# A decoder trunk on one core: norms at the sublayer boundary taken by halves, their sums moved to VectorE, no filler

## The chip, the core and the metric

The kernel runs on one core of one Trainium2 chip. TensorE (PE) multiplies; ScalarE (ACT), VectorE (DVE) and GpSimd (POOL) work beside it; each engine takes its instructions in the order written and waits on semaphores. SyncE (SP) issues most DMAs. The metric is the device time of one execution in microseconds: 1083.14 us, the median of 3 runs from 1082.77 to 1083.49.

## The reference

Two layers, each a macaron: a half-step SwiGLU FFN, a token mixer (native sparse attention, NSA, in the first layer; forgetting attention, FoX, in the second), another half-step FFN. That makes six sublayers. Each is wrapped in two RMS norms, and what this case is about is the seam between them:

```python
def rms_norm(x, g):
    y = xf * lax.rsqrt(jnp.mean(xf * xf, axis=-1, keepdims=True) + RMS_EPS)
    return (y * g)
...
    y = swiglu(rms_norm(h, g[0]), w_gate, w_up, w_down)
    h = h + 0.5 * rms_norm(y, g[1])
    u = rms_norm(h, g[2])
```

The input is 256 tokens by 1024 features, float32. For an FFN the factor 0.5 is folded into the norm of y: the mean of squares is multiplied by 4 ahead of the power -0.5.

## The kernel before

**Products.** The 256 tokens are two tiles (t = 0, 1) of 128. Weights come in units of 128 x 2048 float32 (1 MB), through a ring of three slots: `raw` is loaded by SyncE, ScalarE copies it to `whi` (a rounded part), VectorE subtracts to get `wlo` (the rest). Every product is three matmuls, hi*hi, hi*lo and lo*hi (`split_mm`). Activations are split the same way into `xhi`/`xlo` or `hhi`/`hlo`. `w_hi`, `w_lo` and `unit_done` count units converted and used; SyncE loads unit u after `w_lo` has reached u - 2.

**The end of a sublayer.** `close_sublayer` (L1002) multiplies the last two units, first all of tile 0 (then `y_ready`), then all of tile 1 (`unit_done`). The output y of a tile is two PSUM banks of 512 columns. Within a unit PE goes through k = 0, 1 and for each through both banks.

**The seam.** For each tile t: ScalarE squares y with the sum (`square`, L452; `sumsq`), GpSimd scales it to a mean (L347) and raises it to -0.5 (L349, `rstd_ready`), VectorE multiplies y by the post gain (`gain_output`, L663), then adds it times rstd to the residual `res` in two halves of 512 columns (`add_output`, L672; `res_half`, `res_ready`). ScalarE squares the new residual by halves (L466, L468); GpSimd makes the mean of the halves in two instructions (L343, L347) and the power (L349); VectorE normalises with the pre gain in two halves (`norm_input`, L683); PE transposes each half (L1023); ScalarE writes xhi (L478), VectorE xlo (L691).

**The start of a sublayer.** `open_sublayer` (L1032) first issues 7 small matmuls whose result nobody reads (`hold_clock`, the filler; 8 at the very start), then the transposes of tile 0, then tile 0 of the first unit, tile 0 of the second unit with tile 1's transposes in between (before k = 4 and k = 6), then tile 1 of both. The second unit's weights are converted in two halves in the middle of the seam: ScalarE's at L637 and L639, VectorE's at L924 and L930, of which the second sets `w_lo`.

The order of the work is written out by hand. On ScalarE and VectorE it stands at the end of each sublayer's code:

```python
square(s, 1, 0)                # ScalarE, L631
...
gain_output(s, 0)              # VectorE, L919
add_output(s, 0)
... first half of wlo
norm_input(s + 1, 0)
gain_output(s, 1)
split_x(s + 1, 0)
add_output(s, 1)
... second half of wlo
norm_input(s + 1, 1)
split_x(s + 1, 1)
```

## Time and profile before

| | |
|---|---|
| median of 3 runs | 1083.14 us |
| the profiled execution | 1083.23 us |
| its span, first to last instruction | 1081.4 us |
| PE busy | 1050.9 us (97%) |
| VectorE busy | 574.4 us (53%) |
| ScalarE busy | 483.0 us (45%) |
| GpSimd busy | 104.5 us (10%) |
| mean granted TensorE clock | 0.993 |

The profile is one execution taken by the hardware profiler. Times are microseconds from the first instruction. "Idle before <- releaser" names what ended an engine's wait. PE is a matmul, PEld a weight load that runs beside it. A matmul's row is longer than the distance to the next, since they are pipelined; distances between starts are the better measure. The granted clock is 1.00 at 2.4 GHz and 0.50 at 1.2 GHz. Line numbers are those of the kernel before; in the changed kernel the same code stands some lines further on.

### The profile page before, as it was taken

Reading aid. Unit: us, or ns where it says so; the run is one execution under the profiler, and the core shown is the slowest. Engines: PE = TensorE matmul, PEld = TensorE weight load, DVE = VectorE, ACT = ScalarE, POOL = GpSimd, SP = SyncE. Lnnn points to the kernel's source line nnn. Section 1 sums busy time; section 2 is a strip of 40 time slices with the busy share of each in tenths; the row PEclk is TensorE's granted clock in tenths of the full one; section 3 lists DMA queues with packets and bytes.
Section 4 is the critical chain, followed back from the end, with each engine's and each line's share of the span. In section 5 each row is a group of like instructions: output and inputs, shape, how many; then the busy total and the mean of one; then the engine's idle time right before and its main releaser. Section 6 shows DMA issues by size and latency. Waiting matters only on the chain.

```text
span 1081.4 us, 18063 instructions
## 1 busy us (share of the span) xinstructions
PE 1050.9 (97%) x7489; PEld 962.5 (89%) x7489; DVE 574.4 (53%) x645; ACT 483.0 (45%) x615; POOL 104.5 (10%) x207
## 2 busy tenths in 40 slices
PE   6999999999989999999999999999999999999997
PEld 6897999999856799999989999999999779999996
DVE  4543454554487555444566445445555765454444
ACT  4434434454375354444354434444456635434432
POOL 0100000122054200000011000000123420000000
PEclk8999999999989999999999999999999999999999
DMA  9686555477401275655646565555555136556551
GB/s 278 213 304 224 167 192 194 156 221 248 135 2 40 82 244 180 194 187 166 197 150 225 171 196 187 194 183 167 196 156 194 41 97 226 168 190 194 172 178 39
DMA packets 137813, 187.80 MB, mean 174 GB/s; under 512 B 7249, under 2 KB 120102, under 8 KB 137766
## 3 DMA queue, kind: packets, MB, share of 16 engines
q1 hardware_dynamic: 133702, 172.90, 49.8%
q0 software_dynamic: 3920, 14.18, 3.8%
q8 instruction: 34, 0.56, 0.2%
q14 instruction: 13, 0.11, 0.0%
q10 hardware_dynamic: 144, 0.07, 0.0%
HBM read 184.48 MB, written 1.07 MB: 172 GB/s over the span
## 4 chain that ended last, share of the span: by engine, by line
PE 89%; DVE 4%; ACT 2%; issue 2%; POOL 2%; SPq 1%; DMA 1%; DVEq 0%; ACTq 0%
PE ps L943 86%; PE ps L1186 2%; DVE normed L683 1%; POOL ms_half L343 1%; DVE normed L663 1%; ACT ps L466 1%; DMA raw<-in_ffn_w_gate 1%; ACT whi L446 1%; POOL rstd L349 1%; PE ps L1023 1%; DVE xlo L691 0%; DVE probT_buf L769 0%; DVE res L672 0%; SPq L291 0%; SPq L282 0%
## 5 line engine op out<-in xcount | busy, mean ns | idle before, releaser
L651 DVE TENSOR_TENSOR wlo<-raw,whi 128x2048 fp32r<-128x2048 f32 x156 | 358.0, 2295 | 320.1 <-ACT whi L446 320.1
L943 PE MATMUL ps<-xhi,whi 128*128 128x256 f32 x1536 | 435.8, 284 | 0.0
L943 PE MATMUL ps<-xlo,whi 128*128 128x256 f32 x1536 | 434.6, 283 | 0.0
L943 PE MATMUL ps<-xhi,wlo 128*128 128x256 f32 x1536 | 434.6, 283 | 0.0
L446 ACT ACTIVATE whi<-raw 128x2048 fp32r<-128x2048 f32 x156 | 297.5, 1907 | 112.7 <-PE ps L943 110.7
L943 PEld LDWEIGHTS ps<-xhi,whi 128*128 128x128 f32 x1536 | 294.6, 192 | 3.4 <-issue 2.0
L943 PEld LDWEIGHTS ps<-xlo,whi 128*128 128x128 f32 x1536 | 294.7, 192 | 1.6 <-issue 0.2
L943 PEld LDWEIGHTS ps<-xhi,wlo 128*128 128x128 f32 x1536 | 294.7, 192 | 0.0
L943 PE MATMUL ps<-whi,hhi 128*128 128x512 f32 x320 | 125.0, 391 | 0.0
L943 PE MATMUL ps<-wlo,hhi 128*128 128x512 f32 x320 | 125.0, 391 | 0.0
L943 PE MATMUL ps<-whi,hlo 128*128 128x512 f32 x320 | 124.5, 389 | 0.0
L943 PE MATMUL ps<-whi,xhi 128*128 128x256 f32 (+1 forms) x320 | 104.5, 326 | 8.7 <-DVE xlo L691 8.7
L943 PE MATMUL ps<-wlo,xhi 128*128 128x256 f32 (+1 forms) x320 | 101.8, 318 | 0.0
L943 PE MATMUL ps<-whi,xlo 128*128 128x256 f32 (+1 forms) x320 | 101.7, 318 | 0.0
L493 ACT ACTIVATE hhi<-work 128x512 fp32r<-128x512 f32 x36 | 22.7, 631 | 164.3 <-DVE work L698 164.3
L943 PEld LDWEIGHTS ps<-whi,xhi 128*128 128x128 f32 x320 | 62.0, 194 | 14.9 <-issue 7.9
L347 POOL TENSOR_SCALAR ms<-ss 128x1 f32<-128x1 f32 x14 | 4.8, 341 | 718.3 <-ACT ps L470 718.3
L943 PEld LDWEIGHTS ps<-whi,hlo 128*128 128x128 f32 x320 | 60.1, 188 | 12.8
L943 PEld LDWEIGHTS ps<-whi,hhi 128*128 128x128 f32 x320 | 60.2, 188 | 11.5
L943 PEld LDWEIGHTS ps<-wlo,hhi 128*128 128x128 f32 x320 | 60.2, 188 | 11.0
L484 ACT ACTIVATE work<-ps 128x512 f32<-128x512 f32 x44 | 26.3, 598 | 91.6 <-PE ps L943 91.5
L943 PEld LDWEIGHTS ps<-whi,xlo 128*128 128x128 f32 x320 | 62.0, 194 | 3.9
(171 smaller groups left out, 832.0 us busy)
## 6 DMA issues: line engine op xcount, KB each, us to landing
raw<-in_ffn_w_gate SPq DMA_DIRECT2D x44, 1024.0 KB, 5.3
raw<-in_ffn_w_up SPq DMA_DIRECT2D x44, 1024.0 KB, 5.3
raw<-in_ffn_w_down SPq DMA_DIRECT2D x44, 1024.0 KB, 4.9
raw<-in_fox_w_in SPq DMA_DIRECT2D x12, 1024.0 KB, 5.4
raw<-in_nsa_w_in SPq DMA_DIRECT2D x10, 1024.0 KB, 5.3
big<-in_nsa_cmp_w POOLq DMA_DIRECT2D x2, 2048.0 KB, 11.3
raw<-in_nsa_w_out SPq DMA_DIRECT2D x4, 1024.0 KB, 5.0
raw<-in_fox_w_out SPq DMA_DIRECT2D x4, 1024.0 KB, 4.9
```

The source lines that it names most:

```text
L343: nc.gpsimd.tensor_scalar(ms_half[:, j:j + 1], ss_half[:, j:j + 1], scale / D, eps, ALU.mult, ALU.add).then_inc(half_mean, 1)
L349: nc.gpsimd.tensor_tensor(rstd[:, i:i + 1], ms[:, i:i + 1], half[:, :], ALU.pow).then_inc(rstd_ready, 1)
L446: nc.scalar.activation(whi[:, slot, :], raw[:, slot, :], ACT.Copy).then_inc(w_hi, 1)
L466: nc.scalar.activation(ps[:, OB, :], res[:, t, 0:512], ACT.Square, accum_out=ss_half[:, j:j + 1]).then_inc(half_sumsq, 1)
L484: nc.scalar.activation(silu_sb, ps[:, GB, :], ACT.Silu).then_inc(silu_ready, 1)
L493: nc.scalar.activation(dst[:, 0:2, :], src.rearrange("p (a n) -> p a n", a=2), ACT.Copy).then_inc(hhi_ready, 1)
L651: nc.vector.tensor_tensor(wlo[:, slot, :], raw[:, slot, :], whi[:, slot, :].bitcast(F32), ALU.subtract).then_inc(w_lo, 1)
L663: nc.vector.tensor_tensor(normed[:, t, :].rearrange("p (a n) -> p a n", a=2), ps[:, YB + 2 * t:YB + 2 * t + 2, :], g_post[:, :].rearrange( ...
L683: nc.vector.scalar_tensor_tensor(normed[:, t, cols], res[:, t, cols], rstd[:, i:i + 1], g_pre[:, cols], ALU.mult, ALU.mult).then_inc(norme ...
L943: return nc.tensor.matmul(out_, l, r, start=start, stop=stop)
L1023: last = nc.tensor.transpose(ps[:, GB + 2 * t + b, k * P:(k + 1) * P], normed[:, t, (4 * b + k) * P:(4 * b + k + 1) * P], ident)
L1186: last = nc.tensor.transpose(ps[:, GB + a, k * P:(k + 1) * P], prob[b][:, a, k * P:(k + 1) * P], ident)
```

## The change

Six edits, all at the seams:

- **Closing bank by bank.** The last unit of a sublayer is multiplied for bank 0 over both k, then for bank 1; a new semaphore `y_half` tells that bank 0 is complete.
- **Squares by halves.** ScalarE squares y by banks too. The factor (1/D, times 4 for an FFN) moves into the scale of the square, so that the two sums only have to be added.
- **Gain by halves.** VectorE multiplies each bank of y by the post gain by itself.
- **The mean on VectorE.** It adds epsilon to the first half's sum (`half_mean_of`) and then the second half's (`mean_of`). GpSimd keeps only the power. At the kernel's start VectorE adds epsilon inside `norm_input`.
- **Another order.** On ScalarE the residual's squares stand ahead of the first weight half, and tile 1's y is squared around tile 0's xhi. On VectorE the first half of wlo moves from before tile 0's normalisation to behind its xlo.
- **No filler** at the five boundaries; the 8 at the start stay.

```diff
@@ -334,17 +335,7 @@
         def _(pool):
             def rstd_of(s, post, t):
 
-                scale = 4.0 if post and KINDS[s] == "ffn" else 1.0
                 i = norm_index(s, post, t)
-                eps = scale * EPS
-                if not post and s > 0:
-                    j = TT * (s - 1) + t
-                    pool.wait_ge(half_sumsq, j + 1)
-                    nc.gpsimd.tensor_scalar(ms_half[:, j:j + 1], ss_half[:, j:j + 1], scale / D, eps, ALU.mult, ALU.add).then_inc(half_mean, 1)
-                    pool.wait_ge(half_mean, j + 1)
-                    eps = ms_half[:, j:j + 1]
-                pool.wait_ge(sumsq, i + 1)
-                nc.gpsimd.tensor_scalar(ms[:, i:i + 1], ss[:, i:i + 1], scale / D, eps, ALU.mult, ALU.add).then_inc(mean_ready, 1)
                 pool.wait_ge(mean_ready, i + 1)
                 nc.gpsimd.tensor_tensor(rstd[:, i:i + 1], ms[:, i:i + 1], half[:, :], ALU.pow).then_inc(rstd_ready, 1)
...
@@ -449,25 +440,34 @@
                 if u < NUNITS:
                     hi(u, u % RING, u // RING + 1)
 
-            def square(s, post, t):
+            def square(s, post, t, b):
                 i = norm_index(s, post, t)
+                cols = slice(512 * b, 512 * b + 512)
                 if post:
-                    src = ps[:, YB + 2 * t:YB + 2 * t + 2, :]
-                    wait_output(act, s, t)
-                elif s == 0:
-                    src = res[:, t, :].rearrange("p (a n) -> p a n", a=2)
-                    act.wait_ge(res_in[t], 16)
-                if i >= 1:
+                    src = ps[:, YB + 2 * t + b, :]
+                    if b == 0:
+                        act.wait_ge(y_half, TT * s + t + 1)
+                    else:
+                        wait_output(act, s, t)
+                else:
+                    src = res[:, t, cols]
+                    act.wait_ge(res_half if b == 0 else res_ready, TT * (s - 1) + t + 1)
+                if b == 0:
                     act.wait_ge(sumsq, i)
-                if not post and s > 0:
-                    j = TT * (s - 1) + t
-                    act.wait_ge(res_half, j + 1)
-                    nc.scalar.activation(ps[:, OB, :], res[:, t, 0:512], ACT.Square, accum_out=ss_half[:, j:j + 1]).then_inc(half_sumsq, 1)
-                    act.wait_ge(res_ready, j + 1)
-                    nc.scalar.activation(ps[:, MB, :], res[:, t, 512:1024], ACT.Square, accum_out=ss[:, i:i + 1]).then_inc(sumsq, 1)
-                    return
-                nc.scalar.activation(ps[:, OB:OB + 2, :], src, ACT.Square, accum_out=ss[:, i:i + 1]).then_inc(sumsq, 1)
+                root = (2.0 if post and KINDS[s] == "ffn" else 1.0) * D ** -0.5
+                if b == 0:
+                    nc.scalar.activation(ps[:, OB, :], src, ACT.Square, scale=root, accum_out=ss_half[:, i:i + 1]).then_inc(half_sumsq, 1)
+                else:
+                    nc.scalar.activation(ps[:, MB, :], src, ACT.Square, scale=root, accum_out=ss[:, i:i + 1]).then_inc(sumsq, 1)
...
@@ -628,20 +628,26 @@
                     attend(kind, u0 + nproj + 2)
                     for k in range(2, 3):
                         hi_static(u0 + nproj + k + 2)
-                square(s, 1, 0)
+                for b in range(2):
+                    square(s, 1, 0, b)
                 if s + 1 < NSUB:
 
                     u = U0[s + 1] + 1
+                    for b in range(2):
+                        square(s + 1, 0, 0, b)
                     act.wait_ge(raw_in[u % RING], 16 * (u // RING + 1))
                     act.wait_ge(unit_done, u - RING + 1)
                     nc.scalar.activation(whi[:, u % RING, 0:1024], raw[:, u % RING, 0:1024], ACT.Copy).then_inc(second_hi, 1)
-                    square(s + 1, 0, 0)
+                    square(s, 1, 1, 0)
+                    split_x(s + 1, 0)
+                    square(s, 1, 1, 1)
                     nc.scalar.activation(whi[:, u % RING, 1024:2048], raw[:, u % RING, 1024:2048], ACT.Copy).then_inc(w_hi, 1)
-                square(s, 1, 1)
-                if s + 1 < NSUB:
-                    split_x(s + 1, 0)
-                    square(s + 1, 0, 1)
+                    for b in range(2):
+                        square(s + 1, 0, 1, b)
                     split_x(s + 1, 1)
+                else:
+                    for b in range(2):
+                        square(s, 1, 1, b)
 
 
...
@@ -654,30 +660,63 @@
                 if u < NUNITS:
                     lo(u, u % RING)
 
-            def gain_output(s, t):
-                if t == 0:
-                    dve.wait_ge(gpost_in, 16 * (s + 1))
-                wait_output(dve, s, t)
-                dve.wait_ge(sumsq, norm_index(s, 1, t) + 1)
-                nc.vector.tensor_tensor(normed[:, t, :].rearrange("p (a n) -> p a n", a=2), ps[:, YB + 2 * t:YB + 2 * t + 2, :],
-                                        g_post[:, :].rearrange("p (a n) -> p a n", a=2), ALU.mult).then_inc(yg_ready, 1)
-            def add_output(s, t):
+            def half_mean_of(i, eps):
+                dve.wait_ge(half_sumsq, i - 1)
+                nc.vector.tensor_scalar(ms_half[:, i:i + 1], ss_half[:, i:i + 1], eps, None, ALU.add).then_inc(half_mean, 1)
+            def mean_of(i):
+                dve.wait_ge(sumsq, i + 1)
+                dve.wait_ge(half_mean, i - 1)
+                nc.vector.tensor_tensor(ms[:, i:i + 1], ss[:, i:i + 1], ms_half[:, i:i + 1], ALU.add).then_inc(mean_ready, 1)
+            def gain_output(s, t, b):
 
                 i = norm_index(s, 1, t)
-                dve.wait_ge(yg_ready, TT * s + t + 1)
+                cols = slice(512 * b, 512 * b + 512)
...
+                    if t == 0:
+                        dve.wait_ge(gpost_in, 16 * (s + 1))
+                    dve.wait_ge(y_half, TT * s + t + 1)
+                    dve.wait_ge(half_sumsq, i - 1)
+                else:
+                    wait_output(dve, s, t)
+                    dve.wait_ge(sumsq, i + 1)
+                nc.vector.tensor_tensor(normed[:, t, cols], ps[:, YB + 2 * t + b, :], g_post[:, cols], ALU.mult).then_inc(yg_ready, 1)
+            def add_output(s, t, b):
+                i = norm_index(s, 1, t)
+                cols = slice(512 * b, 512 * b + 512)
+                dve.wait_ge(yg_ready, 2 * (TT * s + t) + b + 1)
                 dve.wait_ge(rstd_ready, i + 1)
-                for cols, signal in ((slice(0, 512), res_half), (slice(512, 1024), res_ready)):
-                    nc.vector.scalar_tensor_tensor(res[:, t, cols], normed[:, t, cols], rstd[:, i:i + 1], res[:, t, cols],
-                                                   ALU.mult, ALU.add).then_inc(signal, 1)
+                nc.vector.scalar_tensor_tensor(res[:, t, cols], normed[:, t, cols], rstd[:, i:i + 1], res[:, t, cols],
+                                               ALU.mult, ALU.add).then_inc(res_ready if b else res_half, 1)
+            def first_half_output(s, t):
+                gain_output(s, t, 0)
+                half_mean_of(norm_index(s, 1, t), (4.0 if KINDS[s] == "ffn" else 1.0) * EPS)
+            def rest_of_output(s, t):
+                mean_of(norm_index(s, 1, t))
+                gain_output(s, t, 1)
+                add_output(s, t, 0)
+                add_output(s, t, 1)
 
             def norm_input(s, t):
 
                 i = norm_index(s, 0, t)
                 if t == 0:
                     dve.wait_ge(gpre_in, 16 * (s + 1))
-                dve.wait_ge(res_in[t] if s == 0 else res_ready, 16 if s == 0 else TT * (s - 1) + t + 1)
+                if s == 0:
+                    dve.wait_ge(res_in[t], 16)
+                    dve.wait_ge(sumsq, i + 1)
+                    nc.vector.tensor_scalar(ms[:, i:i + 1], ss[:, i:i + 1], EPS, None, ALU.add).then_inc(mean_ready, 1)
+                else:
+                    half_mean_of(i, EPS)
+                    dve.wait_ge(res_ready, TT * (s - 1) + t + 1)
+                    mean_of(i)
                 dve.wait_ge(rstd_ready, i + 1)
                 for cols in (slice(0, 512), slice(512, 1024)):
...
@@ -915,26 +954,24 @@
                     attend(kind, u0 + nproj + 2, {0: compressed_probs, 1: compressed_values, 2: compressed_transposed} if kind == "nsa" else {})
                     for k in range(2, 3):
                         lo_static(u0 + nproj + k + 2)
-                more = s + 1 < NSUB
-                gain_output(s, 0)
-                add_output(s, 0)
-                if more:
+                first_half_output(s, 0)
+                rest_of_output(s, 0)
+                if s + 1 < NSUB:
                     u = U0[s + 1] + 1
+                    norm_input(s + 1, 0)
+                    first_half_output(s, 1)
+                    split_x(s + 1, 0)
                     dve.wait_ge(second_hi, s + 1)
                     nc.vector.tensor_tensor(wlo[:, u % RING, 0:1024], raw[:, u % RING, 0:1024], whi[:, u % RING, 0:1024].bitcast(F32), ALU.subtract)
-                    norm_input(s + 1, 0)
-                    gain_output(s, 1)
-                    split_x(s + 1, 0)
-                    add_output(s, 1)
+                    rest_of_output(s, 1)
                     dve.wait_ge(w_hi, u + 1)
                     nc.vector.tensor_tensor(wlo[:, u % RING, 1024:2048], raw[:, u % RING, 1024:2048], whi[:, u % RING, 1024:2048].bitcast(F32),
                                             ALU.subtract).then_inc(w_lo, 1)
-                if more:
                     norm_input(s + 1, 1)
                     split_x(s + 1, 1)
                 else:
-                    gain_output(s, 1)
-                    add_output(s, 1)
+                    first_half_output(s, 1)
+                    rest_of_output(s, 1)
 
 
...
@@ -1007,8 +1045,19 @@
                         if t == 0:
                             pe.wait_ge(w_lo, u + i + 1)
                             inputs_ready(i)
-                        for k in range(2):
-                            last = row_products((u + i) % RING, lefts[i], k, t, False, i == 1 and k == 1)
+                        slot = (u + i) % RING
+                        if i == 0:
+                            for k in range(2):
+                                last = row_products(slot, lefts[i], k, t)
+                        else:
+                            wh, wl = wrows(slot)
+                            for b in range(2):
+                                cols = slice(512 * b, 512 * b + 512)
+                                for k in range(2):
+                                    l = [v[:, t * P:(t + 1) * P] for v in lefts[i](k)]
+                                    last = split_mm(ps[:, YB + 2 * t + b, :], l, (wh[:, k, cols], wl[:, k, cols]), False, k == 1)
+                                if b == 0:
+                                    last.then_inc(y_half, 1)
                         if t == 0:
                             if i == 1:
...
@@ -1033,7 +1082,8 @@
 
 
                 u0 = U0[s]
-                hold_clock(IDLE_START if s == 0 else IDLE_BOUNDARY)
+                if s == 0:
+                    hold_clock(IDLE_START)
                 transpose_input(s, 0)
                 tokens(u0, u0 % RING, GB, (0,), 4 * s)
```

What stands in each queue, first on VectorE at the boundary behind the first sublayer (the others are alike), from the first half of wlo to the second tile's normalisation, before:

```order
L924 TENSOR_TENSOR wlo<-raw,whi 128x1024
L683 SCALAR_TENSOR_TENSOR normed<-res,rstd,g_pre 128x512 x2
L663 TENSOR_TENSOR normed<-ps,g_post 128x1024
L691 TENSOR_TENSOR xlo<-ps,xhi 128x4x128 x2
L672 SCALAR_TENSOR_TENSOR res<-normed,rstd,res 128x512 x2
L930 TENSOR_TENSOR wlo<-raw,whi 128x1024
L683 SCALAR_TENSOR_TENSOR normed<-res,rstd,g_pre 128x512 x2
```

The same stretch of VectorE's queue in the changed kernel (L722 is the normalisation, L686 the gain, L694 the residual add, L730 xlo, L965 and L968 the halves of wlo, L666 and L672 the new additions):

```order
L722 SCALAR_TENSOR_TENSOR normed<-res,rstd,g_pre 128x512 x2
L686 TENSOR_TENSOR normed<-ps,g_post 128x512
L666 TENSOR_SCALAR ms_half<-ss_half 128x1
L730 TENSOR_TENSOR xlo<-ps,xhi 128x4x128 x2
L965 TENSOR_TENSOR wlo<-raw,whi 128x1024
L672 TENSOR_TENSOR ms<-ss,ms_half 128x1
L686 TENSOR_TENSOR normed<-ps,g_post 128x512
L694 SCALAR_TENSOR_TENSOR res<-normed,rstd,res 128x512 x2
L968 TENSOR_TENSOR wlo<-raw,whi 128x1024
L666 TENSOR_SCALAR ms_half<-ss_half 128x1
L672 TENSOR_TENSOR ms<-ss,ms_half 128x1
L722 SCALAR_TENSOR_TENSOR normed<-res,rstd,g_pre 128x512 x2
```

The first half of wlo has moved from the head of the stretch to behind xlo, the gain is cut in two with xlo and wlo between its parts, and four small additions have come in.

ScalarE's queue at the same boundary before, from the first output tile's square on (L637 and L639 are the weight halves):

```order
L470 ACTIVATE ps,ss<-ps 128x1024
L637 ACTIVATE whi<-raw 128x1024
L466 ACTIVATE ps,ss_half<-res 128x512
L468 ACTIVATE ps,ss<-res 128x512
L639 ACTIVATE whi<-raw 128x1024
L470 ACTIVATE ps,ss<-ps 128x1024
L478 ACTIVATE xhi<-ps 128x4x128 x2
L466 ACTIVATE ps,ss_half<-res 128x512
L468 ACTIVATE ps,ss<-res 128x512
L478 ACTIVATE xhi<-ps 128x4x128 x2
```

And in the changed kernel (L461 and L463 are the squares of a first and a second half, L640 and L644 the weight halves):

```order
L461 ACTIVATE ps,ss_half<-ps 128x512
L463 ACTIVATE ps,ss<-ps 128x512
L461 ACTIVATE ps,ss_half<-res 128x512
L463 ACTIVATE ps,ss<-res 128x512
L640 ACTIVATE whi<-raw 128x1024
L461 ACTIVATE ps,ss_half<-ps 128x512
L478 ACTIVATE xhi<-ps 128x4x128 x2
L463 ACTIVATE ps,ss<-ps 128x512
L644 ACTIVATE whi<-raw 128x1024
L461 ACTIVATE ps,ss_half<-res 128x512
L463 ACTIVATE ps,ss<-res 128x512
L478 ACTIVATE xhi<-ps 128x4x128 x2
```

The residual's two squares now come before the first weight half, and the second weight half comes behind tile 0's xhi.

## Rows read from the trace of the kernel before

**Rows 1.** The page's part 4: shares of the span in the chain of waits, by engine.

```profile
PE 89%; DVE 4%; ACT 2%; issue 2%; POOL 2%; SPq 1%; DMA 1%; DVEq 0%; ACTq 0%
```

**Rows 2.** Timeline, boundary behind the third sublayer: start, length (us), engine, line, operation, idle before.

```profile
556.93 1.01 ACT L470 ACTIVATE ps<-ps 128x1024 f32<-128x1024 f32 x1 [2.30 <-PE ps L943]
...
559.71 1.06 ACT L637 ACTIVATE whi<-raw 128x1024 fp32r<-128x1024 f32 x1 [1.67 <-PE ps L943]
...
560.67 0.58 ACT L466 ACTIVATE ps<-res 128x512 f32<-128x512 f32 x1
...
561.47 0.61 POOL L343 TENSOR_SCALAR ms_half<-ss_half 128x1 f32<-128x1 f32 x1 [2.50 <-ACT ps L466]
...
562.17 1.72 PE L943 MATMUL ps<-cst 128*128 128x128 f32 x14
...
562.53 0.55 POOL L349 TENSOR_TENSOR rstd<-ms,half 128x1 f32<-128x1 f32 x1
...
563.21 1.41 DVE L683 SCALAR_TENSOR_TENSOR normed<-res,rstd,g_pre 128x512 f32<-128x512 f32 x2 [1.18 <-POOL rstd L349]
...
564.02 1.32 PE L1023 MATMUL ps<-cst,normed 128*128 128x128 f32 x8
...
564.54 1.22 DVE L663 TENSOR_TENSOR normed<-ps,g_post 128x1024 f32<-128x1024 f32 x1
...
564.71 1.26 ACT L478 ACTIVATE xhi<-ps 128x512 fp32r<-128x512 f32 x2 [0.74 <-PE ps L1023]
...
565.68 1.28 DVE L691 TENSOR_TENSOR xlo<-ps,xhi 128x512 fp32r<-128x512 f32 x2
...
566.50 0.35 PE L943 MATMUL ps<-whi,xhi 128*128 128x256 f32 x1 [1.17 <-DVE xlo L691]
...
566.87 1.40 DVE L672 SCALAR_TENSOR_TENSOR res<-normed,rstd,res 128x512 f32<-128x512 f32 x2
...
568.19 1.21 DVE L930 TENSOR_TENSOR wlo<-raw,whi 128x1024 fp32r<-128x1024 f32 x1
...
569.46 0.39 PE L943 MATMUL ps<-whi,xhi 128*128 128x256 f32 x1
...
571.36 0.66 PE L1023 MATMUL ps<-cst,normed 128*128 128x128 f32 x4 [0.20 <-DVE normed L683]
```

**Rows 3.** Timeline of VectorE: two small operations and the next one.

```profile
300.83 0.16 DVE L760 TENSOR_TENSOR fac<-rsum,gate 128x4 f32<-128x4 f32 x1
300.92 0.28 DVE L747 CUSTOM_DVE_ANT_0 normed<-ps,bias 128x128 f32<-128x128 f32 x1
```

**Rows 4.** Timeline: the last square and the last residual add.

```profile
1075.10 1.01 ACT L470 ACTIVATE ps<-ps 128x1024 f32<-128x1024 f32 x1 [4.33 <-PE ps L943]
...
1077.58 1.42 DVE L672 SCALAR_TENSOR_TENSOR res<-normed,rstd,res 128x512 f32<-128x512 f32 x2
```

**Rows 5.** Timeline of VectorE, then of PE, at the kernel's start.

```profile
8.57 1.41 DVE L683 SCALAR_TENSOR_TENSOR normed<-res,rstd,g_pre 128x512 f32<-128x512 f32 x2 [8.57 <-DMA g_pre<-in_norm_g]
10.46 1.22 DVE L794 TENSOR_TENSOR wlo<-raw,whi 128x1024 fp32r<-128x1024 f32 x1 [0.47 <-ACT whi L563]
...
13.56 0.55 PE L943 MATMUL ps<-whi,xhi 128*128 128x256 f32 x1 [2.87 <-DVE xlo L691]
...
14.12 0.41 PE L943 MATMUL ps<-whi,xlo 128*128 128x256 f32 x1
14.34 0.41 PE L943 MATMUL ps<-whi,xhi 128*128 128x256 f32 x1
```

**Rows 6.** Timeline of PE in the NSA sublayer.

```profile
300.86 1.94 PE L1282 MATMUL ps<-cst,pairs 128*128 128x128 f32 x8 [2.67 <-DVE vcmp L908]
```

**Rows 7.** Stretches: bounds; busy PE, PEld, DVE, ACT, POOL; granted clock; DMA share, GB/s.

```profile
11.50:12.00 0.50, 0.00 (x0) 0.00 (x0) 0.50 (x2) 0.50 (x2) 0.00 (x0) 0.91 1.12 354
18.50:19.00 0.50, 0.50 (x5) 0.50 (x5) 0.00 (x0) 0.00 (x0) 0.00 (x0) 0.76 0.75 55
298.50:299.00 0.50, 0.00 (x0) 0.00 (x0) 0.47 (x2) 0.50 (x4) 0.00 (x0) 0.63 0.00 0
```

26 lines of the change are left out of this document (17 added, 9 removed).

## The prediction

> **What bounds the kernel now.** I read the chain of waits first: PE holds 89% of it, VectorE 4%, ScalarE 2%, GpSimd 2% [rows 1]. So only places count where PE has nothing to multiply. The change touches six: the five boundaries between sublayers and the end of the last one. The timeline of one boundary comes second. I take the one after the third sublayer; the four others repeat its pattern, PE's 1.2 us wait for xlo included, so each price is taken five times.
>
> Read from there [rows 2]: the filler starts at 562.17, right behind the last product, and the next real product runs at 566.50, 4.3 us later. In between lies one chain. The first tile's output is complete when ScalarE squares it at 556.93; its residual is squared by halves from 560.67, late because ScalarE was still converting a weight half from 559.71; GpSimd's first addition starts at 561.47 and lasts 0.61; the power starts at 562.53, the normalisation on VectorE at 563.21, the transposes at 564.02, xhi at 564.71, xlo at 565.68 and the product at 566.50. PE then works until 569.46, when the second unit's wlo is just there (its second half started at 568.19), and meets the second tile's transposes at 571.36, which came 0.2 us after PE could have taken them. From there on PE has no further wait before the next ordinary chunk. So two clocks matter: when the first product can start, and when VectorE has delivered (a) wlo of the second unit and (b) the normalised second tile. What is late at (b) is late for good.
>
> **The durations I use**, all [rows 2] unless named. VectorE, start to next start: a pair of 512-column scalar_tensor_tensor 1.33 (563.21 to 564.54) or 1.32 (566.87 to 568.19); the 1024-column gain 1.14 (564.54 to 565.68); an xlo half 0.59 (1.28 for both, 0.69 for one), so I take 0.60 for a gain half, which also reads PSUM; a 1024-column wlo half 1.14, as the gain of equal size. wlo start to PE 1.27, xlo start to PE 0.82, norm start to transposes 0.81, transposes to xhi 0.69, xhi to xlo 0.64. A half square, start to the start of whoever reads the sum, 0.80 on GpSimd (560.67 to 561.47), 0.83 taken on VectorE. Power start to VectorE 0.68 (562.53 to 563.21). The new [128x1] operations of VectorE are not in this trace; the nearest is 128x4: 0.16 long, the next instruction 0.09 later [rows 3]. I take 0.09 where nothing waits for it, 0.20 for a dependent follower, and 0.27 until GpSimd starts its power. The bounds are 0 and 0.25 us for each.
>
> **First tile, new order.** The second bank's square starts at 556.93 as before; the first bank's was done earlier, beside PE. 556.93 + 0.83 (mean) + 0.27 (power) + 0.68 = 558.71: the residual add starts. The gain halves are over by then. Its first half is squared from 559.52 and the second from 560.18 (ScalarE's weight half now stands behind). 560.18 + 0.83 + 0.27 + 0.68 = 561.96, normalisation; + 0.81 = 562.77, transposes. That is 1.25 us before the old 564.02, and just behind the last product, so the filler would have been in the way and its removal costs nothing by itself. ScalarE converts xhi at 563.46, VectorE xlo at 564.10, PE multiplies at 564.92, 1.6 us earlier than 566.50.
>
> **VectorE's row behind it.** In the old order the first wlo half ran while VectorE waited for the power. Now it stands behind xlo, in VectorE's busiest stretch. From 561.96: norm pair 1.33, gain half 0.60, half mean 0.09 gives 563.98; xlo waits to 564.10, its second half (xhi comes 0.66 later) starts at 564.76; + 0.60 = 565.36 first wlo half; + 1.14 = 566.50 mean; power 566.77, back at 567.45 (gain half hidden); adds 1.32 to 568.77; second wlo half + 1.27 = 570.04 at PE. Before: 569.46. **wlo of the second unit comes 0.6 us later, though everything began 1.25 us earlier:** 8.1 us of VectorE instead of 6.2. PE, having started early, finishes its 24 products (2.94 us) at 567.86 and stands still for 2.2 us.
>
> Then (b): 568.77 + 1.14 = 569.91 half mean, + 0.20 mean, + 0.27 power, + 0.68 norm = 571.06, + 0.81 = 571.87 at the transposes, against 571.36. PE, from 570.04 with 12 products, is there at 571.47 and waits. So 0.5 us are lost at each boundary, 5 x 0.51 = 2.6 us. Queued behind this on VectorE are the second tile's xlo and the next wlo, which PE wants only after it has gone through both units again, and the load that w_lo releases, 0.6 us later, whose unit is used a whole chunk later; I price both at nothing. If that cover were gone, each 0.6 us would add up to 0.6 us a boundary, 3 us in all.
>
> **The end.** The last square starts at 1075.10 and the add at 1077.58 [rows 4]. New: 1075.10 + 0.83 + 0.27 + 0.68 = 1076.88, 0.7 us less.
>
> **The start.** The first normalisation waited for g_pre until 8.57, its power long done [rows 5]. VectorE's new epsilon addition stands behind that same wait, so 0.27 + 0.68 now follow: norm at 9.52, pair done 10.85 instead of ready for the wlo at 10.46. That moves wlo, xlo and PE's start at 13.56 by 0.4. PE runs at the half level there, so between 0.2 (the clock rises at the same instant) and 0.4 is lost; 0.3 taken. The bank-by-bank order of the last unit changes no product's count or size: 0.
>
> **The clock.** At two places PE stood still for more than 2.6 us: before 13.56 (2.87) and before 300.86 (2.67) [rows 5, 6]. In both the granted clock fell from 2.4 to 1.2 GHz meanwhile: 0.91 and 0.63 mean in the half microseconds from 11.50 and 298.50, back in the one from 18.50 [rows 7]. At five boundaries PE stood 1.2 us with filler and transposes ahead, and it stayed full. The new stall of 2.2 us, with 0.8 us of further idling shortly before it and no filler, lies between, nearer to the places that fell. At half level a 256-column product starts every 0.215 (14.12 to 14.34) against 0.122 (2.94 / 24), so 43% of the working time is lost. The first fall lasted from about 11.95 to 18.74, 5.2 us of it working: 2.3 us. If the stretch is half as long, 3.4 us, 1.5 us. I take 1.5, since PE is dense again at once here, and one or two falls among the five boundaries: 2.2 us. Bounds 0 and 5 x 2.3 = 11.5.
>
> At one place a rule speaks against halving. The row gives 1.14 for the whole gain and 0.60 for a half, so 0.06 for the cut. The Trainium skill, "VectorE: DVE Perf Modes", section on the TRN2 errata, has a fixed 120 cycles for a PSUM source whatever the size, at 0.96 GHz 0.125 us for each cut: an estimate that by this page would add 0.3 us in all. The row decides.
>
> **Sum.** The profiled execution took 1083.23, its span 1081.4, and the median of the runs is 1083.14, 0.1 below it. 1083.23 + 2.6 (boundaries) + 0.3 (start) - 0.7 (end) = 1085.4 without a fall, + 2.2 = 1087.6 with one or two.
>
> **Rivals.**
> A, longer VectorE row, clock never falls: 1085.4. For it: 2.2 us is short of 2.67. Against: PE's idling is clustered. Chance 0.32. The forecast (same row, one or two falls) 0.38.
> B, three or more falls: 1083.23 + 2.2 + 4 x 1.5 = 1091.4, with 2.3 each 1094.6. For it: the five boundaries are alike, so what happens at one may happen at all. Chance 0.16.
> C, on the other side: the second unit's wlo does not bind, so PE keeps the 1.6 us of its early start. The place is the wait for w_lo ahead of the second unit's products, the price 5 x -1.6 + 0.3 - 0.7 = -8.4, 1074.8. It decides when VectorE's row from norm to second wlo needs under 5.9 us instead of 8.1; gain and loss at the second tile's transposes cancel near 7.6. For it: the small operations may overlap more than I take. Against: the two wlo halves, the norm, gain, xlo and add pairs in that row alone make 7.5 (1.14 + 1.27 + 1.33 + 1.20 + 1.20 + 1.32). Chance 0.14, most of it for a partial gain between 1079 and 1083.
> D, that the power is still slowed on GpSimd: its additions there took 0.61 beside a wlo. In the new order the power always runs beside an idle VectorE or a gain half from PSUM, so this is worth nothing more than A's spread.
>
> **How the numbers follow.** A measurement of this kernel tells about 0.2% from no change, 2.2 us, so between 1081.0 and 1085.3 counts as same. A lies on the upper edge, half of it (0.16) and a part of C (0.05) make same 0.21; the rest of C gives faster 0.09; the forecast, the rest of A and B slower 0.70. The range reaches from 1083.2 (C's far half and a bit of A below it) to 1093.0 (B with four falls at 1.5 inside, with 2.3 outside).
>
> **What would show it.** Right: at each boundary transposes directly behind the last product, first product about 1.6 us earlier against the last one of the old unit, then PE waiting some 2.2 us for wlo, and the second tile's transposes about 0.5 us later than before. A granted clock under 1.00 in the stretches behind that wait decides between the forecast and A. Wrong: no wait for wlo there, or the first wlo half found running while VectorE would otherwise have been idle.

## The result: 1086.32 us, 0.3% slower

The changed kernel took 1086.32 us (median of 8 runs, 1084.86 to 1087.88), the kernel before 1083.10 beside it (8 runs, 1082.77 to 1083.49). The ratio is 1.003, with a 95% interval of 1.002 to 1.0041. So it is slower by 3.2 us. The forecast was 1087.6, the sum without clock falls 1085.4.

The profiled execution took 1086.34, its span is 1084.5 (1081.4 before), and the mean granted clock is 0.987 (0.993 before). The page's chain of waits, its busy time by engine and one costly group come first. In the group the columns are count, busy time, mean ns, idle time before and what ended it.

```profile
PE 1049.7 (97%) x7419; PEld 959.8 (88%) x7419; DVE 581.2 (54%) x703; ACT 486.8 (45%) x639; POOL 89.5 (8%) x173
...
PE 88%; DVE 5%; issue 3%; ACT 2%; POOL 1%; DMA 1%; DVEq 0%; POOLq 0%; ACTq 0%
...
L340 POOL TENSOR_TENSOR rstd<-ms,half 128x1 f32<-128x1 f32 x24 | 13.3, 554 | 767.8 <-DVE ms L672 755.6
```

VectorE has one more per cent of the chain than in [rows 1], GpSimd one less, and GpSimd now holds 24 powers and no addition. Next, what PE waited for (total us, times, longest us):

```profile
PE ps L980 <- DVE wlo L968: 9.8, 5, 2.0
PE ps L980 <- DVE xlo L730: 6.5, 6, 2.3
...
PE ps L1072 <- DVE normed L722: 2.6, 4, 2.0
```

The first row is new: five waits, one at each boundary, of nearly 2 us each, for the second unit's wlo. They are the stalls that the prediction named.

**The boundary behind the third sublayer**, the one shown in [rows 2]; columns as there (start, length, then engine and instruction):

```profile
557.78 0.58 ACT L463 ACTIVATE ps<-ps 128x512 f32<-128x512 f32 x1 [0.67 <-PE ps L980]
...
558.57 0.16 DVE L672 TENSOR_TENSOR ms<-ss,ms_half 128x1 f32<-128x1 f32 x1
...
558.81 0.56 POOL L340 TENSOR_TENSOR rstd<-ms,half 128x1 f32<-128x1 f32 x1 [178.15 <-DVE ms L672]
...
559.48 1.42 DVE L694 SCALAR_TENSOR_TENSOR res<-normed,rstd,res 128x512 f32<-128x512 f32 x2
...
560.93 0.60 ACT L463 ACTIVATE ps<-res 128x512 f32<-128x512 f32 x1
...
562.56 1.42 DVE L722 SCALAR_TENSOR_TENSOR normed<-res,rstd,g_pre 128x512 f32<-128x512 f32 x2 [0.67 <-POOL rstd L340]
...
563.37 1.32 PE L1072 MATMUL ps<-cst,normed 128*128 128x128 f32 x8 [0.19 <-DVE normed L722]
...
563.89 0.69 DVE L686 TENSOR_TENSOR normed<-ps,g_post 128x512 f32<-128x512 f32 x1
...
564.49 0.15 DVE L666 TENSOR_SCALAR ms_half<-ss_half 128x1 f32<-128x1 f32 x1
...
565.53 0.36 PE L980 MATMUL ps<-whi,xhi 128*128 128x256 f32 x1 [0.84 <-DVE xlo L730]
...
565.96 1.22 DVE L965 TENSOR_TENSOR wlo<-raw,whi 128x1024 fp32r<-128x1024 f32 x1
...
569.31 1.22 DVE L968 TENSOR_TENSOR wlo<-raw,whi 128x1024 fp32r<-128x1024 f32 x1
...
570.58 0.39 PE L980 MATMUL ps<-whi,xhi 128*128 128x256 f32 x1 [1.95 <-DVE wlo L968]
...
572.36 1.11 PE L1072 MATMUL ps<-cst,normed 128*128 128x128 f32 x4
```

It is best read from the square of the first tile's second bank, 557.78 here and 556.93 before. I call its start y. The first tile's transposes come 5.59 behind y (7.09 before), the products resume 7.75 behind it (9.57 before), and wlo is at PE 12.80 behind it (12.53 before). VectorE's row, norm to wlo at PE, lasts 570.58 - 562.56 = 8.02 us. The second tile's transposes stand here in a fall of the clock; at the boundary behind the second sublayer, where none came, they start 14.52 behind y:

```profile
377.45 0.38 PE L980 MATMUL ps<-whi,xhi 128*128 128x256 f32 x1 [1.95 <-DVE wlo L968]
...
379.22 0.66 PE L1072 MATMUL ps<-cst,normed 128*128 128x128 f32 x4
```

There y is 364.70. Before, the same distance was 14.46 there, so 0.06 us is lost. At the third boundary it was 14.43 [rows 2]; without a fall it is 14.57 there (e1 below), so 0.14 is lost.

**Where the 3.1 us are.** The y of one sublayer to the y of the next, us of the profiled runs. B1 to B5 are the boundaries in each interval. B5 ends at the second tile's y of the last sublayer, "end" is what follows up to the span's end, and "span" is the sum of the row. The third row is an experiment explained below.

```
                 start    B1      B2      B3      B4      B5     end   span
before          207.87  156.04  193.02  192.98  126.73  198.46  6.33  1081.4
changed         207.51  157.19  193.08  194.49  128.26  198.52  5.49  1084.5
fill in stall   207.55  155.69  193.07  193.14  126.86  198.53  5.46  1080.3
```

At B2 and B5 the change costs 0.06 us each. At B1, B3 and B4 it costs 1.15 to 1.5, and there the granted clock falls. The stretches' rows give length, each engine's busy time and count, then the granted clock, the DMA share and GB/s:

```profile
220.00:224.00 4.00, 3.68 (x18) 3.69 (x19) 1.90 (x5) 0.00 (x0) 1.91 (x5) 0.57 0.63 191
...
377.00:383.00 6.00, 5.48 (x44) 5.28 (x45) 3.41 (x7) 2.55 (x4) 1.66 (x3) 1.00 0.74 243
...
571.50:575.50 4.00, 4.00 (x23) 3.82 (x22) 2.11 (x3) 0.60 (x1) 1.07 (x3) 0.57 1.00 298
572.00:574.00 2.00, 2.00 (x11) 1.82 (x10) 0.97 (x2) 0.49 (x1) 0.57 (x2) 0.50 0.88 284
766.00:770.00 4.00, 4.00 (x22) 3.76 (x21) 2.11 (x3) 0.60 (x1) 1.06 (x3) 0.57 0.97 305
```

A clock of 0.50 is the lower level, 1.2 GHz; 0.57 over 4 us is 3.4 us of it. In stretches of 0.1 us the falls begin at 220.3, 571.9 and 766.5, which is 0, 1.3 and 1.4 us after PE ended its wait for wlo. The products of the fall start 0.21 us apart, not 0.12:

```profile
573.70 0.41 PE L980 MATMUL ps<-whi,xlo 128*128 128x256 f32 x1
573.91 0.41 PE L980 MATMUL ps<-whi,xhi 128*128 128x256 f32 x1
574.12 0.41 PE L980 MATMUL ps<-wlo,xhi 128*128 128x256 f32 x1
```

The boundaries are not the only places at the lower level. In the NSA sublayer, which lies in the interval of B1, it lasts 6.9 us before (298.6 to 305.5) and 10.3 us in the changed kernel (295.4 to 305.7) as in e1 (292.8 to 303.0). So B1 of the changed kernel and of e1 can be compared with each other more safely than either with the kernel before.

### The profile page after: what moved, and what is told of

Its sections match the earlier page's. It is cut to its first block, busy times and chain, and to the rows that moved or that the text cites. A ratio compares the mean times of both kernels' runs of the same rounds, so it can differ in the third digit from the quotient of the medians.

```text
span 1084.5 us, 18002 instructions
## 1 busy us (share of the span) xinstructions
PE 1049.7 (97%) x7419; PEld 959.8 (88%) x7419; DVE 581.2 (54%) x703; ACT 486.8 (45%) x639; POOL 89.5 (8%) x173
## 4 chain that ended last, share of the span: by engine, by line
PE 88%; DVE 5%; issue 3%; ACT 2%; POOL 1%; DMA 1%; DVEq 0%; POOLq 0%; ACTq 0%
PE ps L980 85%; PE ps L1236 2%; PE ps L1072 1%; POOL rstd L340 1%; DVE res L694 1%; ACT whi L437 1%; DMA g_pre<-in_norm_g 1%; DVE wlo L657 1%; DVE normed L722 1%; DVE wlo L968 1%; DVE probT_buf L808 0%; DVE xlo L730 0%; ACT ps L461 0%; ACT ps L463 0%; DVE ms L672 0%
## 5 line engine op out<-in xcount | busy, mean ns | idle before, releaser
L340 POOL TENSOR_TENSOR rstd<-ms,half 128x1 f32<-128x1 f32 x24 | 13.3, 554 | 767.8 <-DVE ms L672 755.6
```

Source lines behind the costliest of these rows:

```text
L340: nc.gpsimd.tensor_tensor(rstd[:, i:i + 1], ms[:, i:i + 1], half[:, :], ALU.pow).then_inc(rstd_ready, 1)
```

## The experiments

The theory: the longer row of VectorE costs almost nothing by itself, and the loss is the clock, which falls because PE stands still for some 2 us in the wait for w_lo. The rivals: the halves and the new order cost time without any fall; or the filler was removed at no loss, being in the way.

All edits are to the changed kernel unless said otherwise. Medians are compared by their ratio to the kernel before on the same chip: 1083.71 us beside e1 to e4, 1083.73 beside e5 to e8, 1083.31 beside e9 to e11. What is said of falls and of distances comes from each kernel's one profiled run.

**e1, unread products in the stall.** Eight 128x128 products that nobody reads, ahead of the second unit's first tile. `hold_clock` gets a second argument for it, the first column that it writes.

```diff
                 tokens(u0, u0 % RING, GB, (0,), 4 * s)
+                if s > 0:
+                    hold_clock(8, S)
                 tokens(u0 + 1, (u0 + 1) % RING, UB, (0,),
```

> The changed kernel with 8 unread 128x128 products (about 2 us of PE) where PE otherwise waits for the second unit's wlo. Theory (the granted clock falls in that wait and this is the whole loss): no fall at the five boundaries, a granted clock of 1.00 there, times close together, and 1082.2 us, which is the time before plus the parts read from the two traces without a fall: start -0.36, five boundaries x +0.06, end -0.84. Rival (the wait itself and VectorE's longer row are the loss, the falls only accompany it): 1085 to 1086.5, as the changed kernel, since the products change nothing about when wlo is there.

Measured 1082.54 us (1082.12 to 1083.89), ratio 0.9991 (0.9982 to 1.0). PE's timeline at the same boundary, y at 556.31, its wait, and the stretch behind it with the granted clock:

```profile
567.00 1.95 PE L980 MATMUL ps<-cst 128*128 128x128 f32 x16
569.11 0.39 PE L980 MATMUL ps<-whi,xhi 128*128 128x256 f32 x1 [0.17 <-DVE wlo L968]
570.88 0.66 PE L1072 MATMUL ps<-cst,normed 128*128 128x128 f32 x4
...
570.00:574.00 4.00, 3.91 (x34) 3.71 (x33) 2.75 (x4) 1.87 (x3) 1.10 (x3) 1.00 0.92 296
```

The first row is the filler (two records for each product). wlo comes 12.80 behind y, as in the changed kernel, so this run changes what PE does in the wait and not the wait's end. At none of the five boundaries does the clock fall. Against the changed kernel, B1, B3 and B4 are shorter by 1.50, 1.35 and 1.40 in the table, and B2 and B5 equal to 0.01. The three sum to 4.25 us, which is the difference of the spans (4.2): the whole loss against e1 is falls of the clock. The rival, 1085 to 1086.5, is refuted. Against the kernel before, what is left is a gain of 1.1 us: start 0.32, end 0.87, intervals B1 to B5 +0.06 in all. That last sum hides two things. B2 to B5 are longer by 0.05, 0.16, 0.13 and 0.07, just as the second transposes are later there (0.06, 0.14, 0.13, 0.07). B1 is 0.35 shorter although its second transposes are 0.11 later, so 0.46 comes from the NSA sublayer and not from the boundary. Among the runs without a fall at B1, that interval lies anywhere from 155.69 to 156.64 (e7).

**e7, three instead of eight.**

> The changed kernel with 3 unread products (0.75 us) in the wait for wlo instead of 8. Theory (a fall needs the long standstill): 1.2 us of standstill remain, as in the kernel before behind its transposes, so the clock stays and the time is that of e1, 1082.5. Rival (the whole gap has to be filled): falls at one or two boundaries remain in some runs, 1083.5 to 1085 with a spread of some us.

1082.82 us (1082.05 to 1083.59), 0.9992 (0.9983 to 1.0001): the same as e1, again with no fall at a boundary, though PE still waits 1.28 us for wlo. Three products are enough here.

**e2, the filler at its old place,** seven products ahead of the first tile's transposes.

```diff
-                if s == 0:
-                    hold_clock(IDLE_START)
+                hold_clock(IDLE_START if s == 0 else 7)
```

> The changed kernel with the 7 unread products back where they were, ahead of the first tile's transposes. Theory: they stand before the wrong gap. They end about 1.7 us after the last real product, so the transposes come 1.2 us later than in the changed kernel and the first product with them, the 2 us wait for wlo shrinks to about 1 us and the clock falls seldom: 1082.2 to 1083.5. VectorE's row is delayed only where xlo waits for the transposes, by up to 1 us a boundary: if that decides, 1085 to 1087. Rival (any filler near the boundary holds the clock, the place is all one): 1082.2.

1090.77 us (1089.02 to 1093.56), 1.0069 (1.0055 to 1.0083): slower than the changed kernel, which neither side expected. Again the third boundary, y at 558.64; the last row is the stretch behind the fifth:

```profile
563.42 1.42 DVE L722 SCALAR_TENSOR_TENSOR normed<-res,rstd,g_pre 128x512 f32<-128x512 f32 x2 [0.67 <-POOL rstd L340]
...
563.88 1.72 PE L980 MATMUL ps<-cst 128*128 128x128 f32 x14
...
565.44 1.04 PE L1072 MATMUL ps<-cst,normed 128*128 128x128 f32 x8
...
572.53 0.38 PE L980 MATMUL ps<-whi,xhi 128*128 128x256 f32 x1 [1.89 <-DVE wlo L968]
574.31 0.66 PE L1072 MATMUL ps<-cst,normed 128*128 128x128 f32 x4
...
894.00:900.00 6.00, 5.28 (x32) 5.28 (x33) 2.99 (x6) 1.29 (x4) 1.10 (x2) 0.72 0.68 224
```

The filler still starts behind the last product, but the first normalised columns are there at about 564.2 now (norm plus 0.8). The transposes start 6.80 behind y, not 5.59: 1.2 us late. xhi, xlo, wlo and the second tile follow them on VectorE, and the second transposes come 15.67 behind y, not 14.57. B1 to B4 cost 0.9 to 1.25 us more than before. The stall for wlo is nearly as long (1.88 to 1.89 us), yet in this run the clock falls only at B5, which costs 2.45 us more than before. So a filler at the old place may well keep off some falls, but it delays the chain at every boundary. Removing it from there was right; what was missing was one in the new stall.

**e3, the kernel before without its boundary filler** (`IDLE_BOUNDARY` 7 to 0).

> The kernel before with only its 7 unread products at the boundaries removed. Theory (the clock falls when PE stands still long enough close together): PE is then idle from the last product to the transposes (1.7 us) and again 1.2 us behind them, so the clock falls at some of the five boundaries, 1.5 us each: 1084.5 to 1088, with a spread of some us between runs. Rival (the filler never held anything): 1083.1, unchanged, spread under 1 us.

1088.22 us (1085.29 to 1089.16), 1.0033 (1.0021 to 1.0045). The clock falls at B1, B2, B4 and B5, and not at B3. The stretches behind B2 and B3:

```profile
374.00:378.00 4.00, 3.17 (x16) 2.98 (x15) 4.00 (x6) 1.93 (x5) 0.87 (x1) 0.50 0.00 0
...
570.00:574.00 4.00, 4.00 (x34) 3.93 (x34) 2.85 (x5) 1.34 (x4) 2.03 (x4) 1.00 0.05 6
```

The old filler was worth 4.5 us in the old order, and the rival (it never held anything) is refuted. Both kernels lose about as much when PE has nothing to do at a boundary.

**e4, the products with whi first.** The second unit's first tile in two passes: 16 products that need only whi, then the 8 with wlo. PE needs w_lo later.

```diff
+            def hi_products(u, slot, bank):
+                pe.wait_ge(w_hi, u + 1)
+                wh, wl = wcols(slot)
+                for k in range(KT):
+                    mm(ps[:, bank, 0:UC], xhi[:, k, 0:P], wh[:, k, :], k == 0, False)
+                    mm(ps[:, bank, 0:UC], xlo[:, k, 0:P], wh[:, k, :], False, False)
...
+                    hi_products(u0 + 1, (u0 + 1) % RING, UB)
+                    lo_products(u0 + 1, (u0 + 1) % RING, UB,
+                                before={4: lambda: transpose_input(s, 1, (0,)), 6: lambda: transpose_input(s, 1, (1,))})
```

> The changed kernel in which the second unit's first tile is multiplied in two passes: 16 products that need only whi (they wait for w_hi), then the 8 that need wlo. Real work then fills the wait. Theory: VectorE's row sets when the second tile's transposes come, so nothing is gained directly; but PE stands still for less than 1 us at a time, the clock stays, and the time is that of e1, about 1082.2, or up to 0.5 us a boundary less if PE has been later than the second tile's xlo (1079.7). Rival (the wait for wlo is itself the bound): 5 x 2 us gained on the changed kernel, 1076 to 1077.

1081.69 us (1081.42 to 1082.75), 0.9982 (0.9973 to 0.9991): faster than before by 0.18%, and no fall at a boundary. PE at the third boundary:

```profile
564.67 0.35 PE L980 MATMUL ps<-whi,xhi 128*128 128x256 f32 x1 [0.84 <-DVE xlo L730]
...
571.50 0.66 PE L1087 MATMUL ps<-cst,normed 128*128 128x128 f32 x4 [1.03 <-DVE normed L722]
...
573.65 0.36 PE L980 MATMUL ps<-whi,xhi 128*128 128x256 f32 x1 [0.58 <-DVE xlo L730]
```

So the rival, by which PE's wait for wlo is itself the bound (1076 to 1077), is refuted. The one stall of 2 us has become two, of 1.03 us for the normalised second tile and 0.58 us for its xlo, with products between them. The intervals B1 to B5 are 155.80, 192.93, 192.98, 126.72 and 198.37, so no interval is longer than before, and in this run little more than the end's gain stays. Its start, 208.20, is the latest of all profiled runs although its code up to there is that of e1 (207.55); the start differs by so much from one execution to the next.

**e5, the old order with the new halves,** and seven fillers at the old place. On ScalarE the first weight half stands ahead of the residual's squares again, and on VectorE the first wlo half ahead of the normalisation (the part on VectorE is shown):

```diff
+                    dve.wait_ge(second_hi, s + 1)
+                    nc.vector.tensor_tensor(wlo[:, u % RING, 0:1024], raw[:, u % RING, 0:1024], whi[:, u % RING, 0:1024].bitcast(F32), ALU.subtract)
                     norm_input(s + 1, 0)
                     first_half_output(s, 1)
                     split_x(s + 1, 0)
-                    dve.wait_ge(second_hi, s + 1)
-                    nc.vector.tensor_tensor(wlo[:, u % RING, 0:1024], raw[:, u % RING, 0:1024], whi[:, u % RING, 0:1024].bitcast(F32), ALU.subtract)
```

> The changed kernel with the order of the second unit's two weight halves as before (first half of whi ahead of the residual's squares on ScalarE, first half of wlo ahead of the first tile's normalisation on VectorE) and the 7 unread products at their old place; halves, bank-by-bank close and the mean on VectorE stay. Theory (moving the half only moves VectorE's 1.15 us from ahead of the normalisation to behind it, worth about nothing for the second tile's transposes): they come within 0.2 us of where the changed kernel has them, the wait for wlo is gone, the clock stays at the boundaries: 1082.0 to 1082.6, the time of e1. Rival (the new order is what brings the first tile forward, and that is worth something): 1083.5 to 1085.

1084.52 us (1083.17 to 1085.42), 1.0007 (0.9999 to 1.0016). No fall at a boundary. Here y is 556.72:

```profile
563.64 1.32 PE L1072 MATMUL ps<-cst,normed 128*128 128x128 f32 x8
...
569.73 0.39 PE L980 MATMUL ps<-whi,xhi 128*128 128x256 f32 x1 [0.82 <-DVE wlo L968]
571.50 0.66 PE L1072 MATMUL ps<-cst,normed 128*128 128x128 f32 x4
```

The filler does not delay the transposes here: they start 0.80 us behind the normalisation (562.84), as in the other orders. The second transposes come 14.78 behind y: 0.35 later than before (14.43), 0.2 to 0.3 later than in the new order (14.57 in e1). So the halves and the small operations lengthen VectorE's work, and the new order gives part of that back: 1.1 us between the spans of e5 (1081.4) and e1 (1080.3), 1.7 between the medians of e5 and e7, which ran on one chip. That the order is worth nothing, as my theory had it, is refuted; the rival's range held.

**e6, the start's epsilon back on GpSimd,** on top of e1: the mean of the first sublayer's normalisation is again GpSimd's work, done before g_pre lands.

> The kernel of e1 (8 unread products in the stall) with only the start's epsilon addition back on GpSimd, so that VectorE's first normalisation no longer has it in front. Theory (the third unit's load, not the first normalisation, sets PE's time after 32 us): the first product is 0.4 to 0.6 us earlier, the first boundary comes no earlier, and the time is that of e1, 1082.5, within 0.3. Rival (the prediction's term: the start costs 0.3): 1082.2, and if the load is hit by an earlier w_lo as in the kernel before, up to 0.4 slower, 1082.9.

1082.98 us (1082.24 to 1083.66), 0.9994 (0.9985 to 1.0003), the same as e1, and as e7 on the same chip. The time alone can't tell theory and rival apart, which lie within 0.5 us; the first y can. The first normalisation starts 0.9 us earlier (8.43 instead of 9.32), and the first y comes at 207.61 instead of 207.55. What is won at PE's start is gone by the third unit, whose load ScalarE then awaits for 1.20 us.

**e8, GpSimd computes the first wlo half,** on top of e4, between the two tiles' powers, so that VectorE's row is 1.14 us shorter. VectorE's own instruction for that half goes, and ahead of the second half VectorE waits for GpSimd (`pool_lo`).

```diff
                         rstd_of(s + 1, 0, t)
+                        if t == 0:
+                            u = U0[s + 1] + 1
+                            pool.wait_ge(second_hi, s + 1)
+                            nc.gpsimd.tensor_tensor(wlo[:, u % RING, 0:1024], raw[:, u % RING, 0:1024], whi[:, u % RING, 0:1024].bitcast(F32), ALU.subtract).then_inc(pool_lo, 1)
```

> The kernel of e4 (products that need only whi first) with the first half of the second unit's wlo on GpSimd, between the first tile's and the second tile's power. Theory (VectorE's row from the first normalisation to the second is the bound): that row is 1.15 us shorter and the second tile's transposes come 1.15 us earlier if GpSimd is done by the second tile's power, 4 us after it starts: 5 x 0.8 to 1.15 gained on e4's 1081.7, so 1076 to 1078. Rival (the two engines hold each other up, as GpSimd's additions were stretched from 0.26 to 0.6 to 0.9 us beside a wlo): its 1024 columns take over 4 us and delay the power, 1082 to 1086.

1092.36 us (1090.66 to 1095.6), 1.0082 (1.0068 to 1.0096), above the theory's range and above the rival's. VectorE and GpSimd at the third boundary:

```profile
564.85 3.50 DVE L727 SCALAR_TENSOR_TENSOR normed<-res,rstd,g_pre 128x512 f32<-128x512 f32 x2 [0.67 <-POOL rstd L341]
...
564.96 2.84 POOL L352 TENSOR_TENSOR wlo<-raw,whi 128x1024 fp32r<-128x1024 f32 x1
```

Both start together, and the normalisation pair takes 3.50 us instead of 1.42. It is the very thing that everything waits for, and the clock falls at all five boundaries.

**e9, the same, but behind the normalisation.** One more wait in GpSimd's queue:

```diff
                             pool.wait_ge(second_hi, s + 1)
+                            pool.wait_ge(normed_ready, 2 * TT * (s + 1) + 2)
```

> The kernel of e8 in which GpSimd starts its half of wlo only when VectorE has finished the first tile's normalisation. e8 showed the two together: the norm pair took 3.50 us instead of 1.42 beside GpSimd's 2.84 us. Theory (the hold-up came from the norm, both of whose large inputs lie in SBUF; gain and xlo read PSUM and do not collide): GpSimd works beside gain and xlo, about 2.9 us, VectorE's durations stay, the second tile's power is up to 0.8 us late behind it, the second tile's transposes come about 0.5 us earlier than in e4: 1081.7 - 5 x 0.5 = 1079.2. Rival (GpSimd and VectorE collide on anything): xlo and gain stretch too, 1083 to 1088.

**1078.86 us** (1078.33 to 1079.43), 0.9957 (0.9943 to 0.997): faster than both kernels, by 0.43% against before.

```profile
560.26 1.41 DVE L728 SCALAR_TENSOR_TENSOR normed<-res,rstd,g_pre 128x512 f32<-128x512 f32 x2 [0.66 <-POOL rstd L341]
...
561.82 2.38 POOL L353 TENSOR_TENSOR wlo<-raw,whi 128x1024 fp32r<-128x1024 f32 x1 [1.59 <-DVE normed L728]
...
562.39 1.35 DVE L736 TENSOR_TENSOR xlo<-ps,xhi 128x512 fp32r<-128x512 f32 x2
...
563.66 0.56 DVE L678 TENSOR_TENSOR ms<-ss,ms_half 128x1 f32<-128x1 f32 x1
```

The norm pair is 1.41 again. Beside GpSimd's subtraction VectorE now does the gain half and xlo, which read PSUM, and neither is stretched (xlo 1.35, as in e1); only the mean, with both inputs in SBUF, takes 0.56 instead of 0.16. The Trainium skill, "GPSIMD Engine Reference", section 1 (Specifications), says that GpSimd shares its ways to SBUF with VectorE and collides with VectorE's instructions that have two SBUF inputs; the rows of e8 and e9 agree. From the first tile's transposes to the second's it is 8.64 us at this boundary and 8.24 to 8.27 at the four others, where e4 has 8.98 or 8.99 at all five. That makes 3.3 us in five boundaries, against 2.8 between the medians. The intervals (155.75, 192.21, 192.65, 125.99, 197.64) are shorter than e4's by 0.05, 0.72, 0.33, 0.73 and 0.73, so B2 to B5 keep all of it. At B1 the boundary is 0.74 shorter too, but the NSA sublayer behind it uses up the gain; the clock's lower level lasts 13.6 us there and 10.2 in e4, which may be the reason and is not shown to be. The third boundary differs by one hop: the residual add starts 1.03 us behind the second tile's power, and 0.65 to 0.66 at the others. Why, the runs don't show.

**e10, GpSimd takes 512 columns, VectorE the other 1536.**

> The kernel of e9 with only 512 of the 2048 columns on GpSimd and the other 1536 in VectorE's last piece. Theory: GpSimd is done in 1.5 us, ahead of the second tile's power, and VectorE's row before the second tile's normalisation is 0.6 us shorter than in e4: 5 x 0.6 gained, 1078.7, with e9 about the same. Rival (one piece of 1536 columns costs more than the cut saves, as the residual adds now wait less and the second tile's squares become the bound): 1081 to 1082.

1080.07 us (1079.15 to 1080.54), 0.9968 (0.9956 to 0.998), between theory and rival. Its interval overlaps that of e9, whose median is the lower: the larger share on GpSimd is at least as good.

**e11, the changed kernel once more,** beside e9 and e10.

> The changed kernel itself, unaltered, on the chip and in the rounds of e9 and e10, to compare it with e1 and e7 on equal terms. Theory (two to four falls of the clock among its boundaries in each run): 1085 to 1088, spread of 2 to 3 us, against 1082.5 to 1083.9 with unread products in the wait. Rival (the difference to e1 was that of two chips): 1083 to 1084.

1087.17 us (1084.82 to 1087.85), 1.0027 (1.0016 to 1.0038). Its profiled run, of 1087.85, has the same waits (`wlo` 9.8 us in five), and this time the clock falls at four boundaries, B1 to B4. At B2, where the first profiled run had none:

```profile
377.50:381.50 4.00, 3.47 (x18) 3.47 (x19) 2.12 (x5) 0.17 (x2) 1.66 (x3) 0.63 0.58 168
```

The rival, a difference of two chips, is refuted. The spans of the changed kernel's eight runs lie at 1083.1, at 1084.4 to 1084.6 (five of them), at 1085.4 and at 1086.1; e1's 1080.3 plus two, three or four falls of 1.4 is 1083.1, 1084.5 or 1085.9. Only the profiled runs show which boundaries fell, so for the others this reading is an inference.

## Why the prediction came out as it did, step by step

The forecast's mechanism is what the trace shows: an early first tile, a longer row of VectorE, a stall at w_lo, falls of the clock in part of the boundaries. 1086.32 lies 1.3 below the forecast and inside its range. But the terms of the sum were not right one by one; two of them missed by 2 us or more, in opposite directions. That the total came so close is luck.

- **First tile earlier: right, 0.25 too small.** Predicted 1.25 us for the transposes, measured 1.50; for the first product 1.6, measured 1.8. The hops that I bounded were rounded up: y to add 1.70 instead of 1.78, second square to norm 1.63 instead of 1.78. The new [128x1] operations take 0.14 to 0.16 us. The hop from xhi to xlo, 0.64, is not in [rows 2], where it is 0.97 behind the gain; it came out as 0.64.
- **VectorE's row: right.** 8.02 us against 8.08 predicted; PE stands 1.95 in a recorded wait against some 2.2.
- **The gain in halves: right.** 563.89 to 564.49 is 0.60 to the next start, as taken. The estimate of 0.125 us for each cut from the Trainium skill, "VectorE: DVE Perf Modes" (section on the TRN2 errata), is not what these rows show.
- **The step that failed: "0.5 us are lost at each boundary, 5 x 0.51 = 2.6".** Measured by the second transposes, 0.06 at B2 and B5 and 0.11 to 0.14 at the three others, 0.5 in all and not 2.6. They were put 14.94 behind y and came at 14.57 at the third boundary (e1). Of the 0.37, 0.25 are the first tile's hops, 0.07 and 0.05 the second tile's two passes over GpSimd; at B2 and B5, where the first transposes follow the last product without a wait, it is 0.05 more. The kernel before stood at 14.43, so the loss was a difference of 0.5 between two chains of 15 us, and small roundings, all of one sign and taken five times, made most of the term.
- **The start: wrong sign, small.** +0.3 predicted, -0.36 measured. PE's first product is 0.62 us late. Of this, 0.27 is g_pre, which lands later in this run (8.84, not 8.57), and the other 0.35 is about the 0.4 predicted:

```profile
8.84 0.15 DVE L715 TENSOR_SCALAR ms<-ss 128x1 f32<-128x1 f32 x1 [8.84 <-DMA g_pre<-in_norm_g]
...
9.75 1.41 DVE L722 SCALAR_TENSOR_TENSOR normed<-res,rstd,g_pre 128x512 f32<-128x512 f32 x2 [0.76 <-POOL rstd L340]
...
14.18 0.55 PE L980 MATMUL ps<-whi,xhi 128*128 128x256 f32 x1 [2.31 <-DVE xlo L730]
```

  But the delay does not reach the first y: e6 takes it away and y does not move. Where the -0.36 comes from the runs don't settle; 207.48 and 208.20 both occur with the same code there, so I call it a spread of the start and not an effect.
- **The end: right, -0.84 against -0.7.** From the square (1079.05) to the add it is 1.62 us, 2.48 before:

```profile
1079.77 0.16 DVE L672 TENSOR_TENSOR ms<-ss,ms_half 128x1 f32<-128x1 f32 x1 [0.54 <-ACT ps L463]
...
1080.67 1.41 DVE L694 SCALAR_TENSOR_TENSOR res<-normed,rstd,res 128x512 f32<-128x512 f32 x2
```

- **The clock: size right, count too low.** Predicted one or two falls of 1.5 us, 2.2 in sum. Measured against e1, three of 1.35 to 1.50 in one profiled run (4.25 us) and four of 1.23 to 1.70 in the other (5.4 us). Rival B's condition, three or more falls, was thus met, while its time of 1091.4 was not, since it stood on the 2.6 us that never came.
- **Rival A** (1085.4, no falls) is refuted by the clock rows. **Rival C's** place was right in this sense: where PE needs w_lo later (e4) the time is below that of before. But the 1.6 us of the early start were not to be had: in e4 the second tile's normalisation is the next to be late, nearly as far from y as before (14.57, 14.43 before). **Rival D**, the power slowed on GpSimd, did not happen (0.55 to 0.56 everywhere).

So the net: +3.1 in the profiled run = 4.25 (three falls) + 0.06 (the rest of the intervals B1 to B5) - 0.36 (start) - 0.84 (end). The 0.06 is about 0.5 for the boundaries less 0.46 in the NSA sublayer. This 0.46 and the start's 0.36 are no more than these two places vary between runs. The sum without falls should have been about 1082.1 to 1082.9, not 1085.4; e1 measured 1082.54.

Open is why the clock falls at B1, B3 and B4 and not at B2 and B5 in one execution, and at B1 to B4 in another. The waits are alike (1.95 at the third boundary and 1.95 at the second), so the recorded wait alone does not decide it.

## What to carry to other kernels

When a stall of the tensor engine is moved and not removed, move its filler with it: three unread products in the new wait were worth about 4 us here (ratio 0.9992, against 1.003 and 1.0027 without), and with seven in the old place the kernel was 8 us slower than that. Better still is to give PE work that doesn't need the late operand (e4), or to shorten the row that delivers it (e9). An idle engine helped with that only where its neighbour read PSUM. In a sum, a term that is a small difference of two long chains and is taken five times needs its hops measured, or a range that says that its sign is open.
